# Splitting the next head pair's weights on ScalarE and VectorE in the middle of an attention pass instead of on GpSimd at its start

## The diff under test

GpSimd has no work left in the phase. SyncE loads the three weight blocks into three buffers at the start of each of the first three passes. ScalarE makes the high parts ahead of steps 14, 17 and 20, and VectorE the low parts ahead of steps 16, 19 and 22.

```diff
+    W_AT = (14, 17, 20)
...
-        raw = s.sb("raw", [P, KD, P])
+        raw = s.sb("raw", [P, 3, KD, P])
...
-        @block.gpsimd
-        def _(pool):
-            pool.sem_inc(w_high, 3)
-            pool.sem_inc(w_low, 3)
-            with pool.Fori(1, PAIRS) as g:
-                for j, off in enumerate((0, K_OFF, V_OFF)):
-                    pool.wait_ge(w_low, g * 3 + j)
-                    pool.dma_start(raw[:], w_in[:, :, ds(g * P + off, P)]).then_inc(w_loaded, 16)
-                    pool.wait_ge(w_loaded, g * 48 + (16 * (j + 1) - 48))
-                    pool.wait_ge(piece_used, g * PIECES + RING)
-                    pool.nop(nofuse=True)
-                    pool.tensor_copy(w[0][:, j], raw[:]).then_inc(w_high, 1)
-                    pool.wait_ge(w_high, g * 3 + (j + 1))
-                    pool.tensor_tensor(w[1][:, j], raw[:], w[0][:, j].bitcast(F32), ALU.subtract).then_inc(w_low, 1)
...
             with sp.Fori(0, PAIRS - 1) as g:
+                for j, off in enumerate((0, K_OFF, V_OFF)):
+                    if j == 0:
+                        sp.wait_ge(w_low, g * 3 + 3)
+                    sp.dma_start(raw[:, j], w_in[:, :, ds(g * P + (off + P), P)]).then_inc(w_loaded, 16)
                 store_o(g, 0)
...
+            def split_w(g, j):
+                act.wait_ge(w_loaded, g * 48 + 48)
+                act.copy(w[0][:, j], raw[:, j]).then_inc(w_high, 1)
...
                 for n in range(N):
+                    if more and n in W_AT:
+                        split_w(g, W_AT.index(n))
                     if more and n in PIECES_AT:
                         split_piece(g + 1, PIECES_AT.index(n))
                     keep_turned(n)
...
+            dve.sem_inc(w_low, 3)
+            def split_w(g, j):
+                dve.wait_ge(w_high, g * 3 + (j + 1))
+                low(w[1][:, j], raw[:, j], w[0][:, j]).then_inc(w_low, 1)
...
                 for n, (u, i, lead, m) in enumerate(steps):
+                    if more and n - LOW_BEHIND in W_AT:
+                        split_w(g, W_AT.index(n - LOW_BEHIND))
                     if more and n - LOW_BEHIND in PIECES_AT:
                         split_piece(g + 1, PIECES_AT.index(n - LOW_BEHIND))
```

## The program it belongs to

```python
proj = h @ w_in
q, k, v, p, gate_sb, gate_pool = jnp.split(proj, [...], axis=-1)
# stick_breaking_attention, per block of 128 queries:
z = jnp.einsum('bhtd,bhsd->bhts', q[:, :, q0:kv], k[:, :, :kv]) * inv_sqrt_d
past = s_pos < t_pos
log_stay = jnp.where(past, jax.nn.log_sigmoid(-z), 0.0)
log_between = lax.cumsum(log_stay, axis=3, reverse=True) - log_stay
a = jnp.where(past, jnp.exp(jax.nn.log_sigmoid(z) + log_between), 0.0)
outs.append(jnp.einsum('bhts,bhsd->bhtd', a, v[:, :, :kv]))
```

## Baseline

| what | value |
|---|---|
| median of 3 runs | 2729.58 us (2728.11 to 2730.26) |
| the profiled execution's own time | 2732.34 us |
| its span | 2730.3 us |
| busy share of the span: PE, DVE, ACT, POOL | 89%, 59%, 46%, 17% |
| ScalarE CAST of 128x2048, f32 to fp32r, in the experts phase | mean 1910 ns |
| VectorE's first scan of pass 1, its scan that opens step 16 | start at 270.82, at 319.49 us |
| second pass, 449 to 486: PE busy, granted clock | 28.05 us, 0.86 |
| second pass, 486 to 568: PE busy, granted clock | 81.94 of 82.00 us, 1.00 |
| fourth pass, 820 to 856: PE busy, granted clock | 32.90 us, 1.00 |

### Its profile

One profiled execution on the slowest core, in us unless ns is written; L12 is line 12 of the kernel. 1 busy time (PEld: TensorE's weight loads), 2 busy tenths in 40 slices (PEclk: granted clock), 3 DMA queues, 4 the chain that ended last, 5 costly groups with the idle time before them and its releaser, 6 DMA issues. The chain is left out here.

```text
span 2730.3 us, 37852 instructions
## 1 busy us (share of the span) xinstructions
PE 2432.4 (89%) x11754; PEld 1856.1 (68%) x11755; DVE 1610.9 (59%) x1609; ACT 1254.7 (46%) x1783; POOL 471.8 (17%) x475
## 2 busy tenths in 40 slices
PE   4997998998999699999999899669999999999940
PEld 1775466575585378787877688558888888888830
DVE  3454865846738544445443544468667865669839
ACT  2332664745737533333332322127556754557724
POOL 0100202001000053535352111010111111101122
PEclk9998999999999899999999899769999999999975
DMA  7312123031040255555553544248778976679897
GB/s 263 112 70 74 28 63 95 17 91 52 20 118 7 93 158 177 161 177 161 177 162 100 181 155 154 74 185 338 287 284 309 400 294 246 243 285 401 342 360 320
DMA packets 226340, 493.85 MB, mean 181 GB/s; under 512 B 20227, under 2 KB 136963, under 8 KB 200644
## 3 DMA queue, kind: packets, MB, share of 16 engines
q1 hardware_dynamic: 186036, 357.00, 36.7%
q0 software_dynamic: 28832, 103.82, 11.2%
q10 hardware_dynamic: 11376, 31.86, 3.0%
HBM read 408.22 MB, written 84.41 MB: 180 GB/s over the span
## 5 line engine op out<-in xcount | busy, mean ns | idle before, releaser
L1686 DVE TENSOR_TENSOR moe_low<-moe_raw,moe_high 128x2048 fp32r<-128x2048 f32 x192 | 431.1, 2285 | 77.3 <-ACT moe_high L1787 77.3
L1787 ACT CAST moe_high<-moe_raw 128x2048 fp32r<-128x2048 f32 x192 | 357.2, 1910 | 52.1 <-issue 38.2
L880 DVE TENSOR_TENSOR_SCAN att_prod<-att_stay,att_prod,all_causal 128x512 f32<-128x512 f32 x192 | 244.0, 1326 | 45.6 <-ACT att_stay L776 45.5
L995 PE MATMUL mix_gate_ps<-mix_hT_high,mix_wg_high 128*128 128x512 f32 x512 | 200.8, 392 | 33.6 <-DVE mix_hT_low L1105 24.1
L687 PEld LDWEIGHTS att_turned<-all_ident,att_prod 128*128 128x128 f32 x1088 | 118.6, 143 | 132.8 <-DVE att_prod L880 109.5
L997 PE MATMUL mix_gate_ps<-mix_hT_high,mix_wg_low 128*128 128x512 f32 x512 | 199.7, 390 | 0.0
L996 PE MATMUL mix_gate_ps<-mix_hT_low,mix_wg_high 128*128 128x512 f32 x512 | 199.7, 390 | 0.0
L785 ACT COPY att_prodT<-att_turned 128x512 f32<-128x512 f32 (+3 forms) x320 | 154.9, 532 | 86.5 <-PE att_turned L687 85.3
L1134 DVE TENSOR_TENSOR mix_gate<-mix_gate,mix_branch_ps 128x512 f32<-128x512 f32 x64 | 43.9, 687 | 240.0 <-PE mix_branch_ps L997 239.9
L687 PE MATMUL att_turned<-all_ident,att_prod 128*128 128x128 f32 x1088 | 163.7, 288 | 20.4 <-DVE att_prod L880 17.3
L776 ACT ACTIVATE att_stay<-att_z 128x512 f32<-128x512 f32 (+3 forms) x320 | 154.1, 536 | 33.2 <-PE att_z L675 32.4
(11 more groups left out here) (284 smaller groups left out, 5528.3 us busy)
## 6 DMA issues: line engine op xcount, KB each, us to landing
moe_raw<-in_w_exp_gate SPq DMA_DIRECT2D x64, 1024.0 KB, 7.2
moe_raw<-in_w_exp_up SPq DMA_DIRECT2D x64, 1024.0 KB, 8.7
moe_raw<-in_w_exp_down SPq DMA_DIRECT2D x64, 1024.0 KB, 7.7
mix_raw_g<-in_w_in SPq DMA_DIRECT2D x64, 512.0 KB, 4.0
att_x<-hT_rows SPq DMA_DIRECT2D x100, 256.0 KB, 3.3
y_rows<-moe_y ACTq DMA_DIRECT2D x44, 512.0 KB, 8.3
mix_raw_mod<-in_w_ada POOLq DMA_DIRECT2D x32, 512.0 KB, 5.3
y_rows<-moe_zero SPq DMA_DIRECT2D x21, 512.0 KB, 6.7
```

The source lines that it names most:

```text
L880: dve.tensor_tensor_scan(prod[:, n % PROD_RING, h, 0:m * P], stay[:, n % 2, h, 0:m * P], mask, start, ALU.mult, ALU.max).then_inc(prod_don ...
L995: pe.matmul(to, w[0][:, k], x[0][:, k], start=(k == 0), stop=False)
L1686: eng.tensor_tensor(low[:, c], raw[:, c], high[:, c].bitcast(F32), ALU.subtract).then_inc(low_done[c], 1)
L1787: act.copy(high[:, c], raw[:, c]).then_inc(high_done[c], 1)
```

## Expected

Pass starts were taken as bound by the chain scores, sigmoid, scan, transposes, slowed by GpSimd's splits, and later parts by TensorE. 2729.6 - 29.0 (pass starts) + 1.5 (mid-pass splits) = 2702.1 us, range 2697 to 2711.

## Measured

Change in run time: -0.47%.

| kernel | median us | runs, range | against before, 95% interval |
|---|---|---|---|
| before | 2728.63 | 5, 2725.6 to 2730.26 | 1 |
| changed | 2717.17 | 5, 2714.51 to 2718.25 | 0.9953 [0.9941, 0.9964] |

A forecast was written before the change was run, and what follows sets the result against it.

The forecast's parts named there:

- hold up VectorE's scans: Start of a pass: while GpSimd splits weights, VectorE's scans of one size go from 1251 to 3308 ns.
- The step that failed: Starts of passes 2 and 3: against the fourth pass, 52.71 versus 42.47 us to step 16, each loses 10.2 us.
- The gain of pass 1: First scan to step 16: pass 1 takes 48.67 us, the fourth 40.1, so removing GpSimd's splits wins 8.6 us.
- The price of the splits in mid-pass: Middle of three passes: ScalarE's copies and VectorE's subtractions cost almost nothing; 0.5 us a pass allowed, 1.5 in all.

## Afterwards

### Why the prediction was wrong

In short: taking GpSimd's work away was worth about what was forecast in pass 1, but in passes 2 and 3 a second cost stood behind it, that of the jump back to the head of the loop, made longer by the new loads. So 11.5 us were saved where 27.5 us were forecast.

**The cause of the gain.** GpSimd's copies and subtractions at the start of a pass hold up VectorE's scans, which set the pace there. That was read rightly: scans of 128x512 took up to 3308 ns beside them and take 1269 ns without. The changed kernel with its loads issued 20 us later took 2712.8 us. With the same elementwise work of GpSimd put back into it alone, on buffers of its own, without any load and with nothing that waits for it, it took 2728.4 us, the time of before. Two rows of the kernel before show the hold-up (start us, busy us), first GpSimd's, then VectorE's:

```profile
451.82 2.37 POOL L586 TENSOR_TENSOR att_w_low<-att_raw,att_w_high 128x1024 fp32r<-128x1024 f32 x1
...
452.42 2.32 DVE L854 TENSOR_TENSOR att_dvT<-qkv_vT 128x512 f32<-128x512 f32 x1
```

VectorE's operation, which takes 0.68 us undisturbed, begins 0.6 us behind GpSimd's and ends at 454.74, 0.55 us after GpSimd's end at 454.19: it hardly moves until GpSimd is done. The Trainium skill says in "SBUF — State Buffer", "SBUF: two separate sides", that the port pair which VectorE and GpSimd share is an exclusive lock, for a VectorE operation with two inputs in SBUF against a GpSimd one that reads SBUF, and that the other one blocks for the whole instruction. These rows agree with that. The runs show the mutual hold-up; they don't show the port itself.

**The step that failed.** A stretch is measured here from the low part of q to the scan that opens step 15. The forecast took the fourth pass, which has no weights to split, as the measure of a pass without GpSimd's work: 10.2 us to win in pass 2 and as much in pass 3. But pass 4 lacks a second thing. It stands behind the loop, while passes 2 and 3 are entered by a jump back to the loop's head. The 10.2 us were all put down to GpSimd, though the jump holds the same stretch, and the two overlap: as long as both are there, little more than the longer one shows. With GpSimd gone the jump's cost came to light. Passes 2 and 3 won 5.05 and 0.18 us, 15.2 us less than the 20.4 us forecast for the two.

**What shows it.** With the loop of TensorE, ScalarE and VectorE written out and everything else as in the changed kernel, the time is 2702.3 us, where 2702 us was forecast for the looped one, and the stretches of passes 2 and 3 take 39.5 us like that of pass 4. With GpSimd's splits and the loop written out it is 2727.1 us, against 2729.4 us for the kernel before run beside it. So taking away the jump alone gives 2.3 us (with an interval that reaches zero), GpSimd's work alone 11.5 us, or 16.5 us with the loads issued later, and both together 27.1 us. Writing the loop out also turns counts that the loop computes into constants, but that is not what pays: pass 1 runs the looped program without a jump ahead of it and takes 37.61 us from its first scan to step 15, against 37.54 us written out. Which of the three engines' jumps matters was not tested apart.

**What the jump costs.** With the loads issued later there is hardly a transfer in flight at the jump (DMA share 0.03 and 0.02), and the looped passes start 5.9 and 5.7 us slower than the written-out ones. In pass 2, 2.7 us of it lie ahead of the first scan: VectorE waits 2.65 us and ScalarE 1.26 us, ended by "issue", and ScalarE loads its function table again, 1.28 us (three such loads in the attention phase of the looped kernels, one in the written-out ones). The other 3.2 us lie between the first scan and step 15, and there TensorE's granted clock is low: 0.61 of full over 10 us (0.50 in 2 us windows, the 1.2 GHz level), after TensorE had been idle for part of the gap, where it stays at 1.00 written out without GpSimd's work. That these 3.2 us are the clock's is borne out by the changed kernel itself, though no run changed the clock alone. In its pass 2 the clock is down during the gap and back at 1.00 by 452 us, and from the first scan (449.44) to step 15 it takes 37.60 us, close to the 37.1 us of pass 4; in pass 3 the clock is at 0.50 from 630 to 642 us, behind the gap, and the same part takes 40.69 us. In "Runtime: NRT & Kernel Launch", "Instruction fetch mechanics", the Trainium skill says that a taken branch to a page that is not held forces a fetch by DMA before execution goes on. By that rule a written-out loop shows no such gap, and the runs agree: in the six microseconds of the jump the looped kernel has five packets of instructions on the DMA queues, 0.05 MB, and the written-out one none.

**What the new loads add.** The change also has SyncE load three blocks of 512 KB at the head of its loop, just as the other engines jump. The forecast gave these loads no price. With them the wait behind the jump is 5.0 us on VectorE and 5.5 us on ScalarE in pass 3. With the loads issued twenty microseconds later pass 3 became 4.4 us shorter and pass 2 0.7 us longer; the median fell by 4.4 us, to 2712.8, though the intervals of the two kernels overlap. The two passes differ in the clock: the loads lengthen what lies ahead of the first scan in both, by 2.0 us in pass 2 and 4.1 us in pass 3, but in pass 2 the low clock then falls mostly ahead of the first scan, and the part behind it is 2.7 us shorter than with the later loads (37.60 against 40.33 us). The same loads added to the kernel before made gaps of 3.1 and 3.9 us on ScalarE, where there were 1.1 and 1.0. With the loop written out they cost nothing: 2702.3 us at the head, 2702.7 us later. So they delay the start behind a jump, not the work of the pass.

**What was right.** The gain of pass 1, 8.6 us forecast, was 8.14 us: that pass is entered without a jump back in both kernels. The price of the splits in mid-pass was forecast as near nothing, with 1.5 us allowed, and was nothing: each takes 1.05 us on ScalarE and 1.20 us on VectorE, and pass 2 takes from step 15 to its last short scan 62.19 us with them and 62.17 us without. TensorE is busy 62.9 of 63 us there in both kernels.

**The sum by the traces.** 8.14 + 5.05 + 0.18 = 13.4 us won in the three passes; pass 4 begins 14.1 us earlier than before, of which 0.9 us were there when the phase began. The medians give 11.5 us. The two traced executions lie further apart than that, 2732.34 and 2717.17 us, since the one of before is longer than its median of 2728.63 us.

Left open: which part of the 2.7 us ahead of the first scan is the wait for instructions and which the table load, since both went when the loop was written out; why the gap itself grows more in pass 3 than in pass 2 under the loads; and where the 2.3 us of the kernel with GpSimd's splits and the written-out loop come from, if they are there at all: in its one trace the starts of passes 2 and 3 are 0.3 and 0.5 us shorter and that of pass 1 is 1.3 us longer.

### What to carry to other kernels

When one iteration serves as the measure for another, list everything in which they differ, control flow included: a last iteration behind the loop pays no jump, no reloaded table and, here, no lowered clock. Two causes that hold the same stretch don't add up; taking one away gives only what it stands out above the other. When an engine stands idle, look also at when the lowered clock falls: in a gap it costs little (37.60 us from the first scan to step 15 here), behind it the work runs slower (40.69 us). Keep large transfers away from the moment at which the engines jump back, or write the loop out.

### What the runs showed of the hardware that was not expected

- A jump back of TensorE, ScalarE and VectorE, all close in time, cost 5.7 to 5.9 us of a pass of some 180 us with hardly a load in flight (DMA share 0.02 to 0.03), and 10.0 us in one pass with 1.5 MB in flight (49.59 against 39.55 us).
- The loads in flight did no harm to straight-line programs: at 143 GB/s the start of the pass ran as at 1 GB/s, at a clock of 1.00 both times.
- GpSimd's work and the jump cost 9.9 and 5.9 us of a pass's start and together hardly more than the larger: 49.79 us with both, 49.47 us with GpSimd alone, 45.48 us with the jump alone, 39.54 us with neither.
- The lowered clock comes with either cause. With GpSimd's work and no jump TensorE's granted clock was 0.50, the 1.2 GHz level, from 459 to 469 us; with the jump and no GpSimd work it was 0.50 from 446 to 458 us. Both times TensorE had just been waiting for other engines for part of the time.
